# A hybrid decoder layer on one core: scale and shift in four channel parts, input blocks begun early, filler products, and a recut end

### Which function is being tuned?

```python
mod = silu(c) @ w_ada + b_ada                     # (1024) @ (1024, 6144)
shift_m, scale_m, gate_m, shift_f, scale_f, gate_f = jnp.split(mod, 6, axis=-1)
h = rms_norm(x, norm_mix_w) * (1.0 + scale_m) + shift_m
z = h @ w_in                                      # q,f,i,g of HGRN2; q,k,v; indexer; two gates
y_a = hgrn2_branch(...) @ w_proj_a                # gated linear recurrence
y_b = dsa_branch(...) @ w_proj_b                  # indexer scores, top 64 keys, softmax, values
x = x + gate_m * ((sigmoid(gate_a) * y_a + sigmoid(gate_b) * y_b) @ w_out)
h = rms_norm(x, norm_ffn_w) * (1.0 + scale_f) + shift_f
# each token: top 4 of 32 experts, clamped SwiGLU, (1024 x 2048) and (1024 x 1024) weights each
x = x + gate_f * moe_block(h, w_router, b_router, w_mlp1, b_mlp1, w_mlp2, b_mlp2)
return rms_norm(x, final_norm_w)
```

### Which lines change?

The first eight mod tiles are cut by channels: a tile now holds all eight rows of 256 channels of scale or shift, and after each pair of tiles a quarter of `hT` is made by ScalarE. TensorE takes the last one or two rows of each tile itself. The first three input blocks get places and PSUM banks of their own, their transfers go out among the mod tiles, and they are multiplied quarter by quarter as `hT` grows. Products whose result nobody reads (`keep_busy`, and three at the start) are put in ahead of some waits. The sections of gate_m and of the second shift move later, block 3 is run between the indexer scores and block 7 between the logits. The projections give their result transposed, so the merged activations need no transposes. At the end more tiles of the last two pairs are cut in halves, the running sum is gated and added to `x` before the last pair's share comes, and VectorE gates the result of the last but one pair in place of a copy by ScalarE. Left out below: names and counts of semaphores, and the path for experts with more than 64 tokens.

```diff
+FIRST_IN = 3
+FIRST_AFTER = {1: 0, 3: 1, 5: 2}
 Z_IQ, Z_IK, Z_KV, Z_QB, Z_F, Z_Q, Z_V, Z_G, Z_GATE = 0, 2, 3, 4, 6, 8, 10, 12, 14
 
 
 def mixer_stream():
 
-    tiles = []
-    tiles += [("ada", n) for n in range(8)]
-
-    ada_after = {2: 4, 5: 1, 6: 1, 7: 1, 8: 3, 11: 1, 13: 1, 16: 1, 17: 1, 18: 1, 19: 1}
-    ada = 8
-    for n in range(len(Z_BLOCKS)):
+    tiles = [("ada", n) for n in range(9)]
+
+    ada_after = {3: 1, 7: 2, 8: 2, 9: 2, 12: 1, 13: 1, 14: 1, 15: 1, 16: 1, 17: 1, 18: 1, 19: 1}
+    ada = 9
+    for n in range(FIRST_IN, len(Z_BLOCKS)):
...
+        gate_sum = z[:, 18:20, :].rearrange("p a n -> p (a n)")
+        first_in = [level_x[:, :, :, :].rearrange("p a h t -> p (a h t)"), z[:, 14:18, :].rearrange("p a n -> p (a n)"),
+                    z[:, 10:14, :].rearrange("p a n -> p (a n)")]
...
+            if kind == "ada" and n < 8:
+                c0 = D * (1 - n % 2) + 256 * (n // 2)
+                return w_ada[0].rearrange("(p j) n -> p j n", j=KC)[:, :, c0:c0 + 256]
...
-        LAST_CUTS = (0, 2048, 3072, 4096)
+        HALF_CUTS = (0, 2048, 4096)
+        CUTS = {(LAST, 3): HALF_CUTS, (PREV, 4): HALF_CUTS, (PREV, 5): HALF_CUTS, (LAST, 4): HALF_CUTS,
+                (LAST, 5): (0, 2048, 3072, 4096)}
...
-        BROW_BANKS = (4, 5, 6, 7, 4, 5, 6, 7)
-        SHARED_ADA = (6, 7)
-        H_ORDER = (0, 2, 1, 3, 4, 6, 5, 7)
+        BROW_BANKS = (4, 5, 6, 4, 4, 4, 4, 4)
+        BROW_FREE = (0, 0, 0, 1, 4, 5, 6, 7)
+        PE_ROWS = (2, 2, 1, 1, 1, 1, 1, 1)
...
+                if n not in FIRST_AFTER:
+                    continue
+                i = FIRST_AFTER[n]
+                dst, full, _ = tile_at("in", i)
...
+            nc.scalar.activation(small[:, 67:68], ident[:, 0:1], ACT.Sqrt)
+            a.wait_ge(ln_in, 1)
+            nc.scalar.activation(small[:, 3 * TT:4 * TT], small[:, 3 * TT:4 * TT], ACT.Sqrt).then_inc(ln_out, 1)
...
-            for k in (0, 1, 4, 5):
-                nc.scalar.activation(hT[:, k, :], ps[:, k // 2, T * (k % 2):T * (k % 2) + T], ACT.Identity,
-                                     scale=mix_col[:, 32 + k:33 + k], bias=mix_col[:, 24 + k:25 + k]).then_inc(hT_act, 1)
-
+            brow_copy(2)
+            brow_copy(3)
+
+            def first_columns(q):
+
+                for k in (2 * q, 2 * q + 1):
+                    a.wait_ge(col_mm, 2 * q + 1)
+                    a.wait_ge(pre_ready, 1)
+                    last = nc.scalar.activation(mix_col[:, 32 + k:33 + k], ps[:, 5, 64 + k:65 + k], ACT.Identity,
+                                                scale=mix_col[:, 16 + k:17 + k], bias=ffn_col[:, 32 + k:33 + k])
+                last.then_inc(col_used, 1)
+                for k in (2 * q, 2 * q + 1):
+                    a.wait_ge(col_mm, 2 * q + 2)
+                    last = nc.scalar.activation(mix_col[:, 24 + k:25 + k], ps[:, 5, 72 + k:73 + k], ACT.Identity,
+                                                bias=mix_col[:, k:k + 1])
+                last.then_inc(col_used, 1)
+                a.wait_ge(tr_mm, 2)
+                a.wait_ge(col_used, 2 * q + 2)
+                for k in (2 * q, 2 * q + 1):
+                    nc.scalar.activation(hT[:, k, :], ps[:, k // 2, T * (k % 2):T * (k % 2) + T], ACT.Identity,
+                                         scale=mix_col[:, 32 + k:33 + k], bias=mix_col[:, 24 + k:25 + k]).then_inc(hT_act, 1)
+
+            for q in range(4):
+                brow_copy(4 + q)
+                first_columns(q)
...
-            y_out(PREV, PREV * TILES + 10)
...
+            def first_tile(n, lo=0, hi=KC):
+
+                dst = acc[:, n % 2, 256 * (n // 2):256 * (n // 2) + 256]
+                w, full, at = tile_at("ada", n)
+                v.wait_ge(full, at)
+                rows = KC - PE_ROWS[n]
+                for j in range(lo, min(hi, rows)):
+                    if j == 0:
+                        step(V.tensor_scalar(dst, w[:, 0, :], cc[:, 1, 0:1], None, ALU.mult))
+                        continue
+                    ins = V.scalar_tensor_tensor(out=dst, in0=w[:, j, :], scalar=cc[:, 1, j:j + 1], in1=dst,
+                                                 op0=ALU.mult, op1=ALU.add)
+                    if j < rows - 1:
+                        step(ins)
+                    else:
+                        after(ada_used, n + 1, ins)
...
-            ada_tile(0, 2)
-            ada_tile(0, 3)
-            ada_section(1)
-            mod_section(0)
-            mod_section(1)
-            v.wait_ge(tr_mm, 2)
-            for k in (2, 3, 6, 7):
-                V.tensor_scalar(hT[:, k, :], ps[:, k // 2, T * (k % 2):T * (k % 2) + T], mix_col[:, 32 + k:33 + k],
-                                mix_col[:, 24 + k:25 + k], ALU.mult, ALU.add).then_inc(hT_dve, 1)
-
+            first_tile(0, 3)
+            first_tile(1)
+            v.wait_ge(rows_ready, 1)
+            after(pre_ready, 1, V.scalar_tensor_tensor(out=ffn_col[:, 32:40], in0=mix_col[:, 8:16], scalar=1.0,
+                                                       in1=mix_col[:, 16:24], op0=ALU.add, op1=ALU.mult))
+            for n in range(2, 8):
+                first_tile(n)
...
-            ada_section(2)
+            ada_tile(2, 0)
+            ada_tile(2, 1)
...
-            ada_section(3)
+            ada_tile(2, 2)
+            ada_tile(2, 3)
+            ada_tile(3, 0)
+            ada_tile(3, 1)
+            ada_tile(3, 2)
+            ada_tile(3, 3)
...
-                if n == 1 or n == 5:
-                    ada_tile(4, 2 + n // 4)
+                if n in (1, 3, 5, 7):
+                    ada_tile(4, n // 2)
...
+                ga, gb = (z[:, Z_GATE + 4 * k + u, :] for k in range(2))
+                step(V.tensor_tensor(ga, ga, ps[:, 2 * (u % 2), :], ALU.mult))
+                step(V.tensor_tensor(gb, gb, ps[:, 2 * (u % 2) + 1, :], ALU.mult))
+                after(merged, u + 1, V.tensor_tensor(hT[:, 2 * u:2 * u + 2, :].rearrange("p k t -> p (k t)"), ga, gb, ALU.add))
...
+                into = x_sb if isinstance(g, int) and g == LAST else yacc
+                dst = into[:, n // 2, 512 * (n % 2):512 * (n % 2) + 512]
                 V.tensor_tensor(dst, dst, ps[:, Y_BANKS[n], :], ALU.add).then_inc(y_added, 1)
+
+            def gated_y(hf):
+
+                cols = slice(512 * hf, 512 * hf + 512)
+                V.tensor_tensor(ysb[:, cols], ps[:, 4 + hf, :], gate_f[:, cols], ALU.mult).then_inc(yg_ready, 1)
...
+            def first_rows_pe(n):
+
+                w, full, at = tile_at("ada", n)
+                pe.wait_ge(full, at)
+                pe.wait_ge(rows_ready, 1)
+                if n > 0:
+                    pe.wait_ge(col_used, n)
+                q, lo = n // 2, 64 + 8 * (n % 2)
+                for j in range(KC - PE_ROWS[n], KC):
+                    for m in range(2):
+                        k = 2 * q + m
+                        last = mm(ps[:, 5, lo + k:lo + k + 1], w[:, j, P * m:P * m + P], cc[:, 1, j:j + 1],
+                                  start=(j == KC - PE_ROWS[n] and m == 0), stop=False)
+                last.then_inc(ada_rows, 1)
+
+            def first_columns(n):
+
+                pe.wait_ge(ada_used, n + 1)
+                q, lo = n // 2, 64 + 8 * (n % 2)
+                for m in range(2):
+                    k = 2 * q + m
+                    last = mm(ps[:, 5, lo + k:lo + k + 1], acc[:, n % 2, P * k:P * k + P], upper[:, 1, 0:1], start=False, stop=(m == 1))
+                last.then_inc(col_mm, 1)
...
+            pe.wait_ge(ld_x, 16)
+            for _ in range(3):
+                mm(ps[:, 7, :], x_sb[:, 0, 0:P], x_sb[:, 0, 0:512], start=True, stop=True)
...
+            def keep_busy(count, bank):
+
+                for _ in range(count):
+                    mm(ps[:, bank, :], x_sb[:, 0, 0:P], x_sb[:, 0, 0:512], start=True, stop=True)
...
+            def z_first(n, q):
+
                 w, full, at = tile_at("in", n)
                 pe.wait_ge(full, at)
-                if n == 0:
-                    pe.wait_ge(brow_ready, 7)
-                if n == 2:
-                    pe.wait_ge(hT_act, 4)
-                if n >= 2:
+                bank = ps[:, z_bank(n), :]
+                for k in (2 * q, 2 * q + 1):
+                    pe.wait_ge(hT_act, k + 1)
+                    if n < 2:
+                        for j in range(2):
+                            last = mm(bank[:, T * j:T * j + T], w[:, k, P * j:P * j + P], hT[:, k, :],
+                                      start=(k == 0 and j == 0), stop=(k == KC - 1 and j == 1))
+                    else:
+                        mm(bank[:, 0:T], w[:, k, 0:P], hT[:, k, :], start=(k == 0), stop=False)
+                        for tt in range(TT):
+                            last = mm(bank[:, T + 72 * tt:T + 72 * tt + 72], hT[:, k, tt * P:(tt + 1) * P], w[:, k, P:200],
+                                      start=False, stop=(k == KC - 1 and tt == 1))
+                if q == 3:
+                    last.then_inc(z_mm, 1)
...
```

(187 more changed lines are left out.)

166 lines of the change are left out of this document (59 added, 107 removed).

### Where does the old version spend its time?

One profiled execution on the slowest core, in us unless ns is written; L12 is line 12 of the kernel. 1 busy time (PEld: TensorE's weight loads), 2 busy tenths in 40 slices (PEclk: granted clock), 3 DMA queues, 4 the chain that ended last, 5 costly groups with the idle time before them and its releaser, 6 DMA issues.

```text
span 1243.0 us, 14293 instructions
## 1 busy us (share of the span) xinstructions
PE 1129.8 (91%) x5677; PEld 576.3 (46%) x5677; DVE 394.1 (32%) x832; ACT 197.1 (16%) x423; POOL 16.0 (1%) x29
## 2 busy tenths in 40 slices
PE   6999999999998898989898989898898989898987
PEld 5878899768433243434242433334242333242432
DVE  6486783534523030303030303122130303030325
ACT  3115423002111010102020201011010101020112
POOL 0120000000000000000000000000000000000000
PEclk9889999999999999999999999999999999999998
DMA  9995652757989999999999999999999999999994
GB/s 358 321 325 203 212 172 99 271 226 316 363 360 431 431 430 430 432 431 431 431 430 431 430 431 431 432 431 431 431 432 431 431 430 431 430 431 430 427 430 175
DMA packets 69047, 467.00 MB, mean 376 GB/s; under 512 B 8308, under 2 KB 33192, under 8 KB 43800
## 3 DMA queue, kind: packets, MB, share of 16 engines
q1 hardware_dynamic: 66368, 460.11, 89.5%
q0 software_dynamic: 1616, 6.23, 1.4%
q10 hardware_dynamic: 1032, 0.23, 0.1%
HBM read 463.93 MB, written 2.62 MB: 375 GB/s over the span
## 4 chain that ended last, share of the span: by engine, by line
PE 71%; DMA 26%; DVE 1%; issue 1%; SPq 1%; ACT 1%; DVEq 0%; ACTq 0%
DMA raw_ring<-in_w_mlp_dram 25%; PE ps L1877 20%; PE ps L1900 18%; PE ps L1604 7%; PE ps L1858 5%; PE ps L1593 4%; PE ps L1852 3%; PE ps L1910 3%; PE ps L1737 2%; PE ps L1748 2%; DMA raw_ring<-in_w_ada_dram 2%; PE ps L1691 1%; PE ps L1589 1%; PE ps L1528 1%; SPq L464 1%
## 5 line engine op out<-in xcount | busy, mean ns | idle before, releaser
L1877 PE MATMUL ps<-raw_b,xs 128*64 128x512 f32 x992 | 337.4, 613 | 59.1 <-DMA raw_ring<-in_w_mlp_dram 31.2
L1877 PE MATMUL ps<-raw_ring,xs 128*64 128x512 f32 x1040 | 355.2, 620 | 24.5 <-DMA raw_ring<-in_w_mlp_dram 23.6
L1877 PEld LDWEIGHTS ps<-raw_b,xs 128*64 128x64 f32 x992 | 109.2, 141 | 275.3 <-issue 233.1
L1384 DVE COPY hs_lin<-ps 128x512 f32<-128x512 f32 x16 | 11.1, 691 | 544.1 <-PE ps L1877 544.1
L1877 PEld LDWEIGHTS ps<-raw_ring,xs 128*64 128x64 f32 x1040 | 115.5, 142 | 109.4 <-issue 109.4
L1900 PE MATMUL ps<-raw_b,act 128*64 128x512 f32 x528 | 122.1, 602 | 3.4 <-DMA raw_b<-in_w_mlp_dram 2.7
L1900 PE MATMUL ps<-raw_ring,act 128*64 128x512 f32 x496 | 113.4, 595 | 0.0
L831 ACT ACTIVATE h<-ps 128x512 f32<-128x512 f32 x16 | 9.6, 597 | 486.4 <-PE ps L1877 486.4
L1604 PE MATMUL ps<-raw_ring,hT 128*128 128x256 f32 x384 | 84.5, 379 | 0.0
L1604 PEld LDWEIGHTS ps<-raw_ring,hT 128*128 128x128 f32 x384 | 72.3, 190 | 9.4
L1900 PEld LDWEIGHTS ps<-raw_b,act 128*64 128x64 f32 x528 | 38.4, 138 | 74.6 <-issue 74.6
(11 more groups left out here) (315 smaller groups left out, 854.3 us busy)
## 6 DMA issues: line engine op xcount, KB each, us to landing
raw_b<-in_w_mlp_dram SPq DMA_DIRECT2D x93, 2048.0 KB, 16.7
raw_ring<-in_w_mlp_dram SPq DMA_DIRECT2D x92, 2048.0 KB, 17.8
raw_ring<-in_w_ada_dram SPq DMA_DIRECT2D x24, 1024.0 KB, 9.6
raw_ring<-in_w_in_dram SPq DMA_DIRECT2D x20, 1024.0 KB, 7.4
raw_ring<-in_w_mlp_dram SPq DMA_DIRECT2D x8, 1024.0 KB, 8.4
raw_ring<-in_w_out_dram SPq DMA_DIRECT2D x4, 1024.0 KB, 9.0
raw_ring<-in_w_proj_a_dram SPq DMA_DIRECT2D x2, 1024.0 KB, 10.4
raw_ring<-in_w_proj_b_dram SPq DMA_DIRECT2D x2, 1024.0 KB, 10.5
```

The source lines that it names most:

```text
L1877: last = mm(ps[64 * ab:64 * ab + 64, nb, :], xs[:, 2 * i + j, SLOTS * ab:SLOTS * ab + SLOTS], expert_slot(slot_of(g, i, ab))[:, 2 * FF * j ...
```

### What were the times without the change?

| stretch, us | PE busy, us | DVE busy, us | granted PE clock | GB/s |
|---|---|---|---|---|
| 0:20 | 11.22 | 10.33 | 1.00 | 343 |
| 20:40 | 17.98 | 11.59 | 0.62 | 368 |
| 40:60 | 20.00 | 9.90 | 0.95 | 341 |
| 60:80 | 18.02 | 13.94 | 0.74 | 319 |
| 80:100 | 18.71 | 14.54 | 1.00 | 242 |
| 100:120 | 19.31 | 16.13 | 1.00 | 197 |
| 120:140 | 20.00 | 12.81 | 1.00 | 215 |
| 140:160 | 20.00 | 16.67 | 1.00 | 234 |
| 160:180 | 20.00 | 17.86 | 1.00 | 157 |
| 180:200 | 20.00 | 8.97 | 1.00 | 157 |
| 280:300 | 20.00 | 8.36 | 1.00 | 374 |
| 400:800 | 356.76 | 76.61 | 0.97 | 431 |
| 800:1200 | 360.63 | 86.69 | 0.97 | 431 |
| 1220:1243 | 14.02 | 10.52 | 0.86 | 91 |

### Did it help?

The edit cost 1.3% of the run time.

The changed kernel took 1262.69 us (median of 4 runs), the one before 1246.77 us (4 runs): ratio 1.0134, 95% interval 1.0116 to 1.0153, so 16 us slower. The profiled execution of the changed kernel took 1266.58 us, with a span of 1264.8 us; it is some 4 us above the median of its kernel.

What follows compares the result with a forecast made beforehand. It took an almost gapless TensorE chain from 37 to about 310 us, then expert weights streaming at 431 GB/s, as the bounds. 1246.1 less 15 (front) less 3 (end) gave 1228 us, range 1219 to 1238.

Steps and rivals of the forecast that it cites:

- The part that held: Expert stage: its weights stream at 431 GB/s and set the pace, so a shift of its start is kept.
- about 15 us of gain in the two together: Stages ahead of the expert stage: earlier input blocks, interleaving and dropped transposes, less waits for VectorE, gain about 15 us.
- The blocks end near 44 us, about 16 us earlier: Front: three quarters of the first three input blocks are multiplied early, so they end near 44 us, not 60.53 us.
- two smaller terms: Front: VectorE's products of 256 columns take 0.33 to 0.45 us each, ending near 35 us; last mod data lands about 34 us.
- Interleaving gives back 2 us more: Front: the low clock had stretched the first block and the old ada(2) product; interleaving gives back 2 us.
- Its top-k, softmax and level work will be waited for: I take off 5 us: From 60 to 180 us VectorE is 65 to 90% busy; TensorE, 16 us ahead, waits for it, costing 5 us.
- 3 us gained: End: with tiles in halves TensorE starts earlier and the final product ends about 2 us behind the data, gaining 3 us.
- Without the transposes of merged, 1.7 us go: Ahead of the expert stage: the merged activations need no transposes, which saves 1.7 us.
- The case that the forecast named against itself: Four-part chain and fillers delay the first blocks to 60 us, VectorE holds TensorE 5 us more: 1250 us; slower 0.03.

### Why was the prediction wrong?

The forecast was 1228 us, 18 us faster; measured were 1262.69 us, 16 us slower (ratio to the kernel before 1.0134, 95% interval 1.0116 to 1.0153). The part that held: the expert stage keeps its length (932.8 to 934.7 us in all six traces), so every us that the stages ahead of it gain or lose arrives in the total. Those stages fall into two stretches. The front ends at the first indexer score, which needs the first three input blocks: 62.79 us before, 74.31 us after. The middle goes from there to the first expert product: 246.17 us before, 257.55 us after. The forecast had about 15 us of gain in the two together.

**The main cause of the measured slowdown is the order of work on in-order engines, in two places.** In the middle, two of ScalarE's copies of finished blocks out of PSUM stood behind its exponentials and level work: moving these two lines alone took the kernel from 1.0134 to 1.0057 of the time before, about 9 of the 16 us, and the middle to 247.30 us. In the front, filler products and block products stood on TensorE ahead of column sums that the next steps waited for. Without the fillers another 3 us went (1.0037), and with most of the column sums issued first another 6.5 us (0.9985), at which point the kernel is level with the one before.

**"The blocks end near 44 us, about 16 us earlier": this step failed.** The three blocks ended at 73.25 us. The step took the last mod tile as the only bound of the front and held TensorE to be free until then. TensorE has no such room: its first product starts at 6.4 to 8.3 us, when the first constants are there, and before the first score it is busy for most of the rest. Time, busy time of TensorE, its weight loads, VectorE, ScalarE and GpSimd, granted clock, DMA share and GB/s, from the start to the first score, of the kernel before and of the changed one without fillers and with the two copies moved:

```profile
0.00:62.79 62.79, 50.45 (x220) 41.38 (x220) 31.81 (x50) 17.56 (x36) 6.56 (x14) 0.86 0.95 340
0.00:66.78 66.78, 50.99 (x219) 40.60 (x219) 32.35 (x77) 21.16 (x51) 4.92 (x11) 0.85 0.96 312
```

Multiplying three quarters of the blocks early only moves that work; added to 8 us of start it gives 59 us at the clock it was granted, not 44 us plus the few us to the first score. The low clock alone does not explain it: an estimate that scales all of the 50.45 us by the mean granted clock of 0.86 gives 43 us, and 51 us with the start. The run that also took the column sums first had 49.09 us of busy time and its first score at 60.80 us, 2 us earlier than the kernel before. Counting the busy time of the engine that is to take the work would have cut the 16 us to 4 at most. The page before had the same warning: over the 309 us ahead of the expert stage TensorE was idle for 16.6 us, 8.3 of them before its first product.

In that sum two smaller terms were off as well. A product of 256 columns takes VectorE 485 ns (median), not the estimated 0.33 to 0.45 us, since 1024 columns take 1285 ns: by these two, 1.04 ns a column and about 220 ns that do not shrink. The trace before already had such a product of 256 columns, at 485 ns (line 1035). The Trainium skill has in "VectorE: DVE Perf Modes", section "The TRN2 errata", that such operations run slower than the architectural spec "by a fixed cost per instruction, not by a constant factor"; the trace agrees that a part of the time is fixed. And the last pair of mod tiles was waited for until 37.75 us, not 34 us. VectorE ended at 44.74 us, not at 35 us; by the forecast's own sum this alone would have moved the 44 us to about 54 us. Neither decided the time, as TensorE's own list reached to about 73 us.

**"Interleaving gives back 2 us more": the clock rose, but the fillers that were to hold it up were put at nothing.** From 20 to 40 us the granted clock was 0.74 after, 0.66 after without the fillers, and 0.62 before. The 12 filler products of the three groups took 17.4 us of the chain (5.75, 5.23 and 6.39 us), themselves at a granted clock of 0.62, 0.69 and 0.56. They do raise the clock for what follows: 24 half products of the blocks (each product shows as two records) took 5.18 us behind them and 7.89 us without. But the second and third group stood in front of work that was ready, since an engine that takes its products in order cannot skip a filler when the awaited data comes. The Trainium skill, "TensorE: Matmul & The Clock Gate", section "Step-by-step: what each phase is for", states that the products "stay in program order"; the trace agrees, with four fillers running from 50.16 to 56.55 us ahead of block products whose data ScalarE had ready at 51.7 us. The net was a loss of 2 to 3 us.

**"Its top-k, softmax and level work will be waited for: I take off 5 us": the right place, the wrong engine for most of it.** The new waits of TensorE between 120 and 180 us sum up to 12.0 us, of which 8.4 us were for ScalarE's copies of finished blocks and only 3.6 us for VectorE. The waits cost more than their length, because the block behind each ran at a lowered clock (9.69 and 8.83 us for 6.91 us). The forecast looked at how busy VectorE was and not at where in ScalarE's list the copy stands that frees a bank; ScalarE itself had been waiting for VectorE's maxima when the first of the two blocks was finished. With the two copies moved, TensorE waited for VectorE's level work for 6.3 us (5.5 and 0.8 us), near the 5 us of the forecast.

**"3 us gained" at the end: the mechanism was right, the net was not.** From the start of the expert stage to the end of the last expert product it is 918.24 us after and 921.39 us before, so halving the last tiles did gain 3.1 us. But ahead of the last four products TensorE then idled for 2.23 us in place of 0.18 us, and the span from the first expert product to the end is only 1.1 us shorter. These products before and after:

```profile
1230.53 3.67 PE L1858 MATMUL ps<-ysb,st 128*128 128x512 f32 x8 [0.18 <-issue]
...
1252.30 3.67 PE L1941 MATMUL ps<-ysb,st 128*128 128x512 f32 x8 [2.23 <-issue]
```

In all later runs the idle time is 2.2 to 2.7 us, and in the three of them with the copies moved these last products took 5.38 us for 3.7 us; there the whole gain of the end is gone (934.18 to 934.67 us from the first expert product to the end, 934.04 us before).

**"Without the transposes of merged, 1.7 us go":** they are gone as said, seen together with the rest of that stage: from the first projection product to the first expert product 69.35 us after and 70.78 us before.

The case that the forecast named against itself, with a chance of 0.03 for slower, had the blocks end at 60 us through the handshakes and the fillers, VectorE holding up TensorE for 5 us more, and 1250 us. It had the fillers and the late blocks right in kind, not in size, and it too left out ScalarE's copies.

### What carries over to other kernels?

Before work is moved ahead of the moment at which its last input lands, add up the busy time of the engine that is to take it: if that engine has no room there, an earlier input buys nothing. When a block is moved ahead on one engine, move with it the copy on the other engine that frees its bank; here the copy's place in that engine's list, not the engine's load, set the wait. Fillers did not pay here, as the awaited data came while they ran. Short work that releases another engine belongs ahead of long work that releases nothing.

### What did the runs show that was not expected?

The wait ahead of the last four products grew from 0.18 to 2.2 us and more when the last expert products ended closer behind their data (data moved until 1246.9 us and the products ended at 1250.1 us; before, the data ended at about 1224 us and the products at 1230.35 us). The profile names no releaser for it; VectorE had given the operand 1.5 us earlier, at 1250.82 us. Between the last expert product and these four, TensorE's program reads a register from memory and takes a branch, in both kernels alike. An instruction transfer on queue q8 lies 2.6 to 3.1 us before the start of the four products in all six traces. In the kernel before it came at 1227.8 us, 2.5 us before the last expert product ended; in the five others it came only 0.4 to 0.5 us before that end (at 1249.7 us in the changed kernel), which leaves the idle time that was measured. That the four products wait for this transfer fits these times, but the profile does not say whose instructions moved, and it was not tried; the cause stays open.

Fillers may make a front less steady: with them the first score came at 74.31 and 70.52 us in two traces with the same front, without them at 67.21 and 66.78 us. In the first of these the granted clock from 6.7 to 20 us was 0.87, in the second 1.00. Two traces of each are too few to show more.
